# Two gate pieces of the attention layer computed ahead of the queries, and activation tables loaded

## The diff under test

Two of the eight native gate pieces are loaded ahead of the query pieces and computed ahead of them; their sums stand in a bank of their own (7), from which VectorE copies them to SBUF before the keys' products use that bank. The first gate piece and the first query piece are loaded in two halves, the first halves with semaphores of their own, and both halves of the core's own x are loaded before any weights. The gate pieces behind the scores are then five, none, and one, where they were five, one and two. Activation tables are loaded by instructions in the program: the square root's set at the beginning, the exponential's before the first operation on the scores, and the others where each is first needed. VectorE subtracts the sums of tiles 2 and 3 after the first round of sums and those of tile 1 after the second, where it waited for both rounds and began with tile 1.

```diff
--- before.py
+++ after.py
@@ -112,6 +112,8 @@
 RS_STEPS = 6
 X_TOKENS_AT, SQUARES_AT, HALVES_AT = 3, 3, 8
 WARM_UP = 16
+EARLY_GATES = 2
+BANK_EARLY = 7
 GATE_TRANSPOSED = 7
 
 
@@ -123,11 +125,11 @@
     def natives(stage):
         return [("n", stage, i) for i in range(GROUP)]
 
-    early = [what for w in range(W_Q, W_GATE) for what in wide(w)]
+    early = [("g", i, 0) for i in range(EARLY_GATES)] + [what for w in range(W_Q, W_GATE) for what in wide(w)]
     gates = [what for w in range(W_GATE, W_OUT0) for what in wide(w)]
     for kt in range(KT):
         early += [("k", kt, 0)] + (gates[0:2] if kt == KT - 3 else [])
-    early += [("g", i, 0) for i in range(GROUP * NATIVE_GATES)] + gates[2:4]
+    early += [("g", i, 0) for i in range(EARLY_GATES, GROUP * NATIVE_GATES)] + gates[2:4]
 
     late = [what for w in range(W_OUT0, W_IN1) for what in wide(w)]
     for stage in range(STAGES * (D // WIDE)):
@@ -153,6 +155,7 @@
 
 
 ORDER = load_order()
+IN_HALVES = (("g", 0, 0), ("wide", W_Q, 0))
 LOADS, SLOT_OF = [what for what, _ in ORDER], [i for _, i in ORDER]
 LOAD_OF = {what: n for n, what in enumerate(LOADS)}
 BEFORE = [[m for m in range(n) if SLOT_OF[m] == SLOT_OF[n]] for n in range(len(LOADS))]
@@ -197,6 +200,7 @@
         rsb = sb("rs_all", [P, Q])
         diag = sb("rs_diagonal", [P, Q])
         small = sb("small", [P, 32])
+        early_gates = sb("early_gates", [P, EARLY_GATES, Q])
         rs_own, rs_1, ssq = small[:, 0:1], small[:, 1:2], small[:, 2:3]
         rs_t, ssq_t, ssq_1 = small[:, 4:8], small[:, 8:12], small[:, 12:16]
         rsn = small[:, 16:28].rearrange("p (a n) -> p a n", a=3)
@@ -267,6 +271,8 @@
         a_exp, a_hi, a_lo = sem("a_exp"), sem("a_hi"), sem("a_lo")
         u_done, u_act, u_dve, u_whole, v_done = (sem(n) for n in ("u_done", "u_act", "u_dve", "u_whole", "v_done"))
         ng_done, ng_read, ng_silu = sem("ng_done"), sem("ng_read"), sem("ng_silu")
+        early_copied = sem("early_copied")
+        half_landed = [sem(f"half_landed{i}") for i in range(len(IN_HALVES))]
         gate_act, gate_t, gate_copied = sem("gate_act"), sem("gate_t"), sem("gate_copied")
         o_done, y_ready, y_hi, y_lo = sem("o_done"), sem("y_ready"), sem("y_hi"), sem("y_lo")
         x1_ready, x1_summed, x1_t = sem("x1_ready"), sem("x1_summed"), sem("x1_t")
@@ -347,9 +353,9 @@
                 return {"k": w_k, "g": w_g, "v": w_v}[kind][g] if kind in "kgv" else w_wide[g, i] if kind == "wide" else w_n[GROUP * g + i]
 
             for n, what in enumerate(LOADS):
-                if n < 2:
-                    tiles = slice(KT // 2 * n, KT // 2 * (n + 1))
-                    sp.dma_start(xq[:, tiles, :], x_q[:, tiles, :]).then_inc(xq_landed[n], 16)
+                for half in range(2 if n == 0 else 0):
+                    tiles = slice(KT // 2 * half, KT // 2 * (half + 1))
+                    sp.dma_start(xq[:, tiles, :], x_q[:, tiles, :]).then_inc(xq_landed[half], 16)
                 late = SLOT_OF[n] - SLOTS
                 if BEFORE[n]:
                     wait_used(LOADS[BEFORE[n][-1]])
@@ -358,7 +364,10 @@
                 elif late >= 0:
 
                     sp.wait_ge(u_done, min(LATE_KT * (late + 1), KT))
-                if n < len(LOADS) - 1:
+                if what in IN_HALVES:
+                    sp.dma_start(slot(what)[:, 0:PART], source(what)[:, 0:PART]).then_inc(half_landed[IN_HALVES.index(what)], 16)
+                    sp.dma_start(slot(what)[:, PART:PIECE], source(what)[:, PART:PIECE]).then_inc(landed[SLOT_OF[n]], 16)
+                elif n < len(LOADS) - 1:
                     sp.dma_start(slot(what), source(what)).then_inc(landed[SLOT_OF[n]], 16)
                 else:
                     sp.dma_start(slot(what)[:, 0:PART], source(what)[:, 0:PART]).then_inc(landed[SLOT_OF[n]], 16)
@@ -395,7 +404,9 @@
             def w_high(n):
 
                 w, i = divmod(n, HALVES)
-                if i % 2 == 0:
+                if n == 0:
+                    act.wait_ge(half_landed[1], 16)
+                elif i % 2 == 0 or n == 1:
                     wait_landed(act, ("wide", w, i // 2))
                 if n == HALVES * W_END - 1:
                     act.wait_ge(end_landed, 16)
@@ -492,10 +503,11 @@
                 nc.scalar.copy(yh[:, heads, :], y_raw[:, heads, :]).then_inc(y_hi, 1)
 
             act.dma_start(prm[:, :], params).then_inc(params_landed, 16)
+            nc.scalar.preload_act_table_set("sqrt_and_others")
             xq_high(0)
+            xq_high(1)
             w_high(0)
             w_high(1)
-            xq_high(1)
             w_high(2)
             w_high(3)
             act.dma_start(mask[:, :], mask_in).then_inc(mask_landed, 16)
@@ -526,18 +538,22 @@
                 if kt >= KT - 2:
                     w_high(HALVES * W_GATE + 2 * (kt - KT + 2))
                     w_high(HALVES * W_GATE + 2 * (kt - KT + 2) + 1)
+            nc.scalar.preload_act_table_set("exp_and_others")
             softplus_abs(0)
             softplus_exp(0)
             softplus_abs(1)
             softplus_exp(1)
+            nc.scalar.preload_act_table_set("natural_log")
             softplus_ln(0)
             softplus_ln(1)
             softplus_high(0)
             softplus_high(1)
+            nc.scalar.preload_act_table_set("exp_and_others")
             weights_exp(0)
             a_high(0)
             weights_exp(1)
             a_high(1)
+            nc.scalar.preload_act_table_set("silu_and_others")
             native_silu(0)
             native_silu(1)
             for kt in range(KT):
@@ -709,11 +727,20 @@
                 nc.vector.tensor_tensor(a_[:, 1, part_of(part)], zm[:, part_of(part)], a_[:, 0, part_of(part)].bitcast(F32),
                                         ALU.subtract).then_inc(a_lo, 1)
 
+            def early_copy():
+
+                dve.wait_ge(ng_done, EARLY_GATES)
+                nc.vector.tensor_copy(early_gates[:, :, :], by_head(ps[:, BANK_EARLY, 0:EARLY_GATES * Q], EARLY_GATES)).then_inc(early_copied, 1)
+
             def gate_scale(j):
                 dve.wait_ge(ng_done, GROUP * (j + 1))
-                heads = slice(GROUP * (WIDE_GATES + j), GROUP * (WIDE_GATES + j + 1))
-                nc.vector.tensor_tensor(gates_t[:, heads, :], by_head(ps[:, BANKS_NG[j], 0:GQ]),
-                                        rsb[:, :].unsqueeze(1).broadcast_to([P, GROUP, Q]), ALU.mult).then_inc(ng_read, 1)
+                first, head = (EARLY_GATES if j == 0 else 0), GROUP * (WIDE_GATES + j)
+                if j == 0:
+                    dve.wait_ge(early_copied, 1)
+                    nc.vector.tensor_tensor(gates_t[:, head:head + EARLY_GATES, :], early_gates[:, :, :],
+                                            rsb[:, :].unsqueeze(1).broadcast_to([P, EARLY_GATES, Q]), ALU.mult)
+                nc.vector.tensor_tensor(gates_t[:, head + first:head + GROUP, :], by_head(ps[:, BANKS_NG[j], first * Q:GQ], GROUP - first),
+                                        rsb[:, :].unsqueeze(1).broadcast_to([P, GROUP - first, Q]), ALU.mult).then_inc(ng_read, 1)
 
             def u_scale(kt, c):
 
@@ -753,11 +780,11 @@
 
             dve.wait_ge(params_landed, 16)
             xq_low(0)
-            w_low(0)
-            w_low(1)
             xq_low(1)
-            for n in range(2, HALVES):
+            for n in range(HALVES):
                 w_low(n)
+                if n == 3:
+                    early_copy()
             dve.wait_ge(own_ssq, 1)
             inverse_rms(0, ps[0:Q, BANK_SSQ, 0:1], rs_own[0:Q, :])
             spread_scales(rs_own, 1.0)
@@ -802,11 +829,12 @@
             softplus_low(0)
             softplus_low(1)
             gate_scale(0)
-            dve.wait_ge(s_done, 2)
-            subtract_sums(1, Z_CHUNKS[GROUPS:2 * GROUPS])
+            dve.wait_ge(s_done, 1)
             subtract_sums(2, Z_CHUNKS[2 * GROUPS:2 * GROUPS + 1])
             subtract_sums(2, Z_CHUNKS[2 * GROUPS + 1:2 * GROUPS + 2])
-            subtract_sums(3, Z_CHUNKS[2 * GROUPS + 2:]).then_inc(d_done, 1)
+            subtract_sums(3, Z_CHUNKS[2 * GROUPS + 2:])
+            dve.wait_ge(s_done, 2)
+            subtract_sums(1, Z_CHUNKS[GROUPS:2 * GROUPS]).then_inc(d_done, 1)
             subtract_sums(0, Z_CHUNKS[0:GROUPS]).then_inc(d_done, 1)
             a_low(0)
             a_low(1)
@@ -1105,11 +1133,18 @@
 
             def native_gate(i):
 
-                wait_landed(pe, ("g", i, 0))
-                j = i // GROUP
+                if i == 0:
+                    pe.wait_ge(half_landed[0], 16)
+                else:
+                    wait_landed(pe, ("g", i, 0))
+                bank = BANK_EARLY if i < EARLY_GATES else BANKS_NG[i // GROUP]
                 weights = slot(("g", i, 0)).rearrange("p (k m) -> p k m", k=KT)
                 for kt in range(KT):
-                    last = nc.tensor.matmul(ps[:, BANKS_NG[j], Q * (i % GROUP):Q * (i % GROUP + 1)], weights[:, kt, :], xq[:, kt, :],
+                    if i == 0 and kt % (KT // 2) == 0:
```

(12 more changed lines are left out.)

## What the kernel has to compute

```python
def stick_breaking_mixer(xn, w_in, w_out):
    q, k, v, gate = jnp.split(xn @ w_in, 4, axis=-1)
    ...
        z = jnp.einsum('bqhd,bkhd->bhqk', q[:, lo:hi], k[:, :hi]) * scale
        strict = jnp.arange(hi)[None, :] < jnp.arange(lo, hi)[:, None]
        log_beta = jax.nn.log_sigmoid(z)
        log_1m_beta = jnp.where(strict, jax.nn.log_sigmoid(-z), 0.0)
        between = lax.cumsum(log_1m_beta, axis=3, reverse=True) - log_1m_beta
        a = jnp.where(strict, jnp.exp(log_beta + between), 0.0)
        o = jnp.einsum('bhqk,bkhd->bqhd', a, v[:, :hi])
    ...
    return (o * jax.nn.silu(gate)) @ w_out
```

## Where the time went without the edit

| | before |
|---|---|
| median of 3 runs | 647.14 us (647.13 to 647.29) |
| the profiled execution's own time | 645.1 us |
| its span on the slowest core | 643.3 us |
| TensorE busy | 622.5 us (97%) |
| VectorE busy | 341.0 us (53%) |
| ScalarE busy | 295.6 us (46%) |
| DMA, 0 to 60 us of the span | 18.69 MB, 311 GB/s |
| granted clock, 5 to 10 / 10 to 15 / 15 to 20 / 20 to 25 us | 0.99 / 0.50 / 0.82 / 0.66 |
| granted clock, 25 to 90 us | 1.00 |

### Profiler output for the unedited kernel

One profiled execution on the slowest core, in us unless ns is written; L12 is line 12 of the kernel. 1 busy time (PEld: TensorE's weight loads), 2 busy tenths in 40 slices (PEclk: granted clock), 3 DMA queues, 4 the chain that ended last, 5 costly groups with the idle time before them and its releaser, 6 DMA issues.

```text
span 643.3 us, 10144 instructions; the slowest of 8 cores (642.1 to 643.3 us)
## 1 busy us (share of the span) xinstructions
PE 622.5 (97%) x4370; PEld 552.4 (86%) x4370; DVE 341.0 (53%) x447; ACT 295.6 (46%) x354; POOL 1.2 (0%) x9
## 2 busy tenths in 40 slices
PE   6999999999999999999999999999999999999787
PEld 5656999999999999998999965679999999999553
DVE  3788433356454252222322289973565564753997
ACT  4665325545439152222212267862534343344584
POOL 0000000000000000000000000000000000000000
PEclk8899999999999999999999999999999999999899
DMA  8999999459419833788549899999999999999990
GB/s 245 331 338 334 326 314 323 189 171 303 181 53 318 286 133 134 257 263 261 198 151 320 282 304 344 340 344 338 338 330 347 342 338 345 326 340 336 343 324 17
DMA packets 30735, 178.65 MB, mean 278 GB/s; under 512 B 3228, under 2 KB 7452, under 8 KB 10268
## 3 DMA queue, kind: packets, MB, share of 16 engines
q1 hardware_dynamic: 30320, 177.29, 82.7%
q10 hardware_dynamic: 372, 0.73, 0.5%
HBM read 177.48 MB, written 0.52 MB: 277 GB/s over the span
## 4 chain that ended last, share of the span: by engine, by line
PE 86%; DVE 9%; ACT 2%; DMA 1%; issue 1%; ACTq 0%; SPq 0%; DVEq 0%
PE ps L978 18%; PE ps L1189 18%; PE ps L1084 10%; PE ps L1146 9%; PE ps L1003 9%; PE ps L1065 8%; PE ps L1165 8%; DVE w_low L304 6%; PE ps L1112 2%; DMA ring<-w_wide 1%; PE ps L1100 1%; PE ps L1010 1%; PE ps L1015 0%; ACT w_high L403 0%; PE ps L1017 0%
## 5 line engine op out<-in xcount | busy, mean ns | idle before, releaser
L304 DVE TENSOR_TENSOR w_low<-ring,w_high 128x1024 fp32r<-128x1024 f32 x102 | 121.3, 1221 | 84.5 <-ACT w_high L403 84.3
L403 ACT CAST w_high<-ring 128x1024 fp32r<-128x1024 f32 x102 | 104.0, 1046 | 93.1 <-PE ps L978 50.0
L304 DVE TENSOR_TENSOR w_low<-late_ring,w_high 128x1024 fp32r<-128x1024 f32 x60 | 71.3, 1218 | 45.9 <-ACT w_high L403 45.8
L403 ACT CAST w_high<-late_ring 128x1024 fp32r<-128x1024 f32 x60 | 61.2, 1047 | 50.2 <-PE ps L1003 32.9
L1084 PE MATMUL ps<-qp,x_halves 128*128 128x288 f32 (+2 forms) x528 | 78.3, 297 | 0.0
L1165 PEld LDWEIGHTS ps<-u,ring 128*128 128x128 f32 x512 | 68.6, 191 | 3.0
L1084 PEld LDWEIGHTS ps<-qp,x_halves 128*128 128x128 f32 x528 | 69.1, 190 | 0.1
L1165 PE MATMUL ps<-u,ring 128*128 128x72 f32 x512 | 66.9, 266 | 0.0
L674 DVE SCALAR_TENSOR_TENSOR qp<-ps,prm,qp 128x360 fp32r<-128x360 f32 (+1 forms) x48 | 29.6, 618 | 63.8 <-ACT qp L430 63.7
L1146 PE MATMUL ps<-a,x_split 128*128 128x180 f32 (+5 forms) x432 | 63.3, 303 | 0.0
L1065 PE MATMUL ps<-q_scaled,ring 128*128 128x72 f32 x512 | 62.8, 271 | 0.1
(11 more groups left out here) (139 smaller groups left out, 708.8 us busy)
## 6 DMA issues: line engine op xcount, KB each, us to landing
ring<-w_wide SPq DMA_DIRECT2D x51, 1024.0 KB, 20.2
late_ring<-w_wide SPq DMA_DIRECT2D x29, 1024.0 KB, 22.6
ring<-w_k SPq DMA_DIRECT2D x16, 1024.0 KB, 14.1
ring<-w_v SPq DMA_DIRECT2D x16, 1024.0 KB, 11.1
late_ring<-w_n SPq DMA_DIRECT2D x16, 1024.0 KB, 21.7
ring<-w_n SPq DMA_DIRECT2D x13, 1024.0 KB, 20.5
ring<-w_g SPq DMA_DIRECT2D x8, 1024.0 KB, 7.8
last_a<-w_wide SPq DMA_DIRECT2D x5, 1024.0 KB, 23.8
```

The costliest lines, as they stand in the source:

```text
L304: return engine.tensor_tensor(wl[:, n % SPLITS, :], raw_part(w, i), wh[:, n % SPLITS, :].bitcast(F32), ALU.subtract)
L403: nc.scalar.copy(wh[:, n % SPLITS, :], raw_part(w, i)).then_inc(w_hi, 1)
```

## Timing with the edit

New time over old: 1.0089, so slower.

The change made the kernel slower: 653.01 us (median), where the kernel before took 647.21 beside it; ratio 1.0089, 95% interval 1.0068 to 1.0109. Timed again in a second session (chip 13) it took 650.21 us beside 644.92, ratio 1.0064 (1.0044 to 1.0083). (A few executions in which one die ran much slower, of both kernels, are left out of these ratios.)

A forecast was written before the change was run, and what follows sets the result against it. TensorE was taken to bound the kernel nearly everywhere, but the weights' stream to set the query stage's end. A 4.9 us cost there less 6.4 saved behind the scores gave -1.5, so 645.6 us, range 643.6 to 647.6.

The forecast's parts named there:

- What bounds the query stage.: Query stage: the weights' stream sets its end; pieces arrive 3.06 us apart and the casts wait for them.
- 70.0 was forecast: End of the query stage: queries end near 70.0 us, a cost of 4.9 us.
- The last query piece lands 6.1 us later.: Weights' stream in the query stage: two gate pieces ahead delay its last piece two spacings, 6.1 us, to about 64.7.
- The two gates run in TensorE's idle start and in the wait for the stream: Ahead of the queries: the two early gates fit TensorE's idle start and stream wait; the queries' cost stays 4.9 us.
- The lag behind the stream that the sum had written off: Query stage: TensorE lagged the stream by some 1.2 us before; the change was to remove that lag.
- The saving behind the scores, 6.4 us.: Behind the scores: 7.3 us of gates plus 0.8 of wait, less 1.4 new wait and 0.3 joins, saves 6.4 us.
- The new wait: Behind the second sums: with one gate there, TensorE waits 1.4 us for the low part.
- the wait that goes: Ahead of the first sums: loading the exponential's table before the scores end removes TensorE's 0.8 us wait.
- The rest shifts as a whole.: After the stretch behind the scores: slots come free earlier by the same amount and everything later shifts unchanged.
- The strongest way to the other side: Query stage: pauses between halves drop TensorE's clock (0.50); queries end 7.5 us later, kernel 648.2 us; slower given 0.11.

## Looking back

### Why the prediction was wrong

The main cause of the measured slowdown is the two gate loads, 2 MB, ahead of a query stage in which neither the stream of weights nor TensorE has time to spare. Without these loads, and with products of the same shape on other data in the gates' place, the kernel took 640.08 us, 4.65 less than the kernel before beside it (644.73); with them it took 650.21 against 644.92, 5.3 more. The loads cost twice. They move the stream's last piece by 7.1 to 7.7 us, which about cancels the 6.36 us saved behind the scores: with the waits around the gates filled by added products, the seven cores that kept their clock to 20 us ended the queries 6.5 to 6.8 us later than the kernel before. And TensorE waits for the loads, its clock halves behind the waits on most cores, and on the slowest core of the changed kernel the queries end 10.0 us later.

- *What bounds the query stage.* The prediction took the stream of weights. That was half of it. The cores that kept their clock ended the queries at 69.9 to 71.8 us with most of the waits filled, where 70.0 was forecast. But TensorE had no slack either: from its first query product to its last it was idle 1.46 of 53.4 us in the kernel before and 1.46 of 54.1 in the changed one, on the slowest core of each. So TensorE's late start and its low clock went straight into the end of the queries, 71.1 to 76.3 us on the eight cores.
- *"The last query piece lands 6.1 us later."* Mis-sized. It landed 7.7 us later on core 3 (58.01 to 65.74), and 7.1 later with the loads than without them on cores that kept their clock (64.49 against 57.39, on two chips).
- *"The two gates run in TensorE's idle start and in the wait for the stream", at a cost of 4.9 us in all.* This is the step that failed. It took TensorE's time there as free, and took it at full clock. The second gate took 7.1 us instead of 3.8 on the slowest core, and the first query product came at 20.9 instead of 11.7, 9.2 us later; with only 1.46 us of idle behind it TensorE couldn't catch up. The lag behind the stream that the sum had written off (1.2 us) was there again, and larger. The other 0.8 us go with stretches of the query stage at a clock of 0.81. The cost was 10.0 us.
- *The saving behind the scores, 6.4 us.* Right: from the scores' end to the weighted x it took 32.10 us instead of 38.46, 6.36 less. The new wait was forecast at 1.4 us and measured at 1.63. The tables and the order of the subtractions alone are worth 0.94 us (643.79 against 644.73), forecast at 0.8 for the wait that goes.
- *"The rest shifts as a whole."* Not in the timed pair: the output projection's stretch took 201.0 us instead of 198.2 on the slowest core, with stretches at a granted clock of 0.81. In the second session the changed kernel showed no such stretch and still lost 5.3 us. What set it off in the first profile stays open; it wasn't isolated.
- *The strongest way to the other side* was named: the clock falls and the queries end 7.5 us later, 648.2 us. The mechanism is the one that came, though the pauses were those ahead of and between the gates rather than those between the halves of the queries. Its size (10.0 us) and its chance (0.11) were far too small. The kernel before already had its clock at 0.50 from 10 to 15 us behind a 3.7 us idle; that row warned of it, and the change put more waits, later, into the same stage. That the waits bring the fall is the best account, not a shown rule: with the loads left out no core's clock fell before 18 us, but with the loads some cores waited 1.0 to 2.4 us ahead of the first gate and kept 1.00.

An estimate of how the 5.3 us of the second session divide: 7.1 for the stream less 6.36 saved is 0.7; the rest, 4.6, belongs to TensorE's waits, its low clock and its lag. Closing most of the waits with 21 warm-up products in place of 16 and 13 more around the gates brought 5.3 down to 3.1, though in the profiled execution one core in eight still halved its clock before 20 us. Its seven other cores had spans of 642.5 to 643.9 us, where the kernel before has 641.4 to 643.8: about the 0.7 us that the sum gives.

### What to carry to other kernels

Work moved into an engine's idle start isn't free if its data must come through the stream that sets the stage's end: price the bytes first (here 3.5 to 3.9 us for each 1 MB piece), then the engine's time. Price that time at the clock that the stretch really has: behind waits of 1 to 3 us around the moved work it was halved before 15 us on six of eight cores, and one core out of eight is enough to set the time. And count the engine's idle time in the stage that follows: here it was 1.46 of 53 us, so nothing that came late was caught up. What can be had without moving bytes (a table loaded before its chain starts, a subtraction taken ahead of the second sums) pays by itself, if little: 0.94 us.

### What was unexpected of the hardware

- The clock fell behind short waits: behind waits of 1.3 and 0.8 us between pieces of gate work (core 6 of the changed kernel), and behind one of 1.5 us on core 6 of the variant with 21 warm-up and 13 added products. It isn't a rule for each core: core 0 of that variant was busy 1.11 of 2 us from 8 to 10 us and kept 1.00, and with 16 warm-up and 13 added products core 7 waited 2.40 us and kept it where core 3 waited 1.64 and lost it. Where the boundary lies, these runs don't show.
- It also fell without a wait. With the two early loads left out and the products kept, seven of eight cores had 0.83 or 0.84 as the mean of 20 to 30 us, right behind the 32 instructions that sum squares one column at a time, though TensorE was busy throughout. Core 3 did the same work and kept 1.00. That the narrow products cause it wasn't tried.
- The stream is slow in places in its first 16 us with the gates in front: from 12 to 14 us the eight cores of the changed kernel moved 203 to 244 GB/s each, at a DMA share of 0.97 to 1.10, where the kernel before moved 307 to 348 and the changed kernel without the two loads 336 to 360. The 1 to 1.6 us beyond the forecast 6.1 may come from there. Whether the gate's load in half pieces does it wasn't tried.
- A granted clock of 0.81 held for about 8 to 15 us at a time on cores of both dies in the output projection in the profiled execution of the changed kernel, and on cores 4 to 7 in the query stage too. None of the five later profiles (chips 8 and 13) has it in the same work, one of them of the unedited changed kernel.
- The exponential's table load took 1.28 us (196.34 less 195.04 is 1.30 in the kernel before, from the load's start to the exponential's). The page "ScalarE: Activation LUTs" of the Trainium skill ("What ACT_TABLE_LOAD costs") states 1283 ns for the load, which agrees, and 2.66 us with the drain for each switch of sets; the rows here show no such second part.
